# DeltaNet state chain: eight links ahead of the rounds, in a bank of its own

## What was changed

The chain keeps its half banks for the whole step. The k k products and the turned n move out of DA's second half: they use the first half of DA and the second half of DB (NN), and so stand behind the copy of kn and behind the row transposes. Links 0 to 7 stand in the front, between its parts and the shares, which are cut finer; the rounds 0 to 4 have three links each. VectorE does links 1 and 2 of the coming chain between the taps of the v convolution, and two taps of the k convolution move into round 0. ScalarE copies the diagonals of nT before it copies the q projection.

```diff
@@ -635,7 +635,7 @@
 EARLY = ([(m, t, i) for m in range(2) for t in range(2) for i in range(2)]
          + [(2, 0, 0), (2, 0, 1), (2, 1, 0), (2, 1, 1)] + [(m, 2, i) for m in range(3) for i in range(2)]
          + [(3, t, i) for t in range(3) for i in range(2)])
-EARLY_CUTS = (0, 2, 4, 6, 8, 10, 11, 13, 14, 16, 17, 18, 19, 20, 21, 22, 23, 24, 24)
+EARLY_CUTS = (0, 2, 4, 5, 6, 7, 8, 10, 11, 13, 14, 16, 17, 18, 19, 20, 21, 22, 23, 24, 24)
 
 
 LATE_SPLITS = (3, 4)
@@ -676,7 +676,10 @@
         BLOCKS = [slice(0, CHUNK), slice(CHUNK, P)]
 
         ZZ = DC[:, 0:2 * P]
-        QROW = slice(HALF, HALF + P)
+        QROW = slice(2 * P, 3 * P)
+
+
+        NN = (DA[:, 0:HALF], DB[:, HALF:2 * HALF])
         chain_bank = ChainBanks(DA[:, HALF:2 * HALF], DB[:, HALF:2 * HALF])
         s = k.dn = Names()
         s.half_done = sem("dn_half_done")
@@ -757,7 +760,7 @@
 
         PIECES = 5 * KT
 
-        CUTS = (0, 3, 6, 12, 18, 24, 25, 26, 27, 28, 29, 30, 31, 32, 33, 36, 37, 38, PIECES)
+        CUTS = (0, 3, 6, 9, 12, 15, 18, 24, 25, 26, 27, 28, 29, 30, 31, 32, 33, 36, 37, 38, PIECES)
 
         V0_COPIED, V1_COPIED = 1, 3
 
@@ -792,9 +795,11 @@
                 if t == EARLY_TILES - 1 and i == 1:
                     last.then_inc(k.w_used, 1)
 
+
+        FRONT = 8
+
         def slot(r, i):
-
-            return 4 * r + i
+            return FRONT + 3 * r + i if r < 5 else len(LINKS)
 
         def pe_step(pe, g):
             h, b = g + 1, g % 2
@@ -811,47 +816,54 @@
             pe.wait_ge(s.silu_done, 3 * g + 1)
 
             after(pe, k.chain.t_done, 2 * g)
+            pe_link(k, pe, chain_bank, g - 1, 0)
             after(pe, k.chain.o_copied, g - 1)
             for c in range(TT):
                 last = pe.transpose(ch(DB, c), ch(kT[b], c), k.ident[:, :])
             last.then_inc(s.turned, 1)
             pe.wait_ge(s.silu_done, 3 * g + 2)
             pe.transpose(DA[:, 0:P], qT[:, :], k.ident[:, :]).then_inc(s.turned, 1)
+            pe_link(k, pe, chain_bank, g - 1, 1)
             share()
-
-            pe.wait_ge(s.squared, 2 * g + 2)
-            after(pe, k.chain.s_done, UPDATES * (g - 1))
-            for c in range(TT):
-                last = pe.matmul(ch(DA, c), ch(kT[b], c), ch(kT[b], c), start=True, stop=True)
-            last.then_inc(s.kk_done, 1)
+            pe_link(k, pe, chain_bank, g - 1, 2)
             share()
+            pe_link(k, pe, chain_bank, g - 1, 3)
+            share()
 
             pe.wait_ge(s.kn_copied, g + 1)
-            for c in range(OWN_CHUNKS):
-                last = pe.matmul(ch(DB, c), ch(kT[b], FIRST_OWN_CHUNK + c), qT[:, :], start=True, stop=True)
-            last.then_inc(s.qk_done, 1)
-
             pe.wait_ge(s.rows_done, g + 1)
             after(pe, s.z_copied, g)
             for c in range(TT):
                 last = pe.transpose(ch(DC, c), rowA[:, c:c + 1].broadcast_to([P, P]), k.ident[:, :])
             last.then_inc(s.an_rows, 1)
+            for c in range(OWN_CHUNKS):
+                last = pe.matmul(ch(DB, c), ch(kT[b], FIRST_OWN_CHUNK + c), qT[:, :], start=True, stop=True)
+            last.then_inc(s.qk_done, 1)
             pe.matmul(DB[:, QROW], rowQ[:, 0:1].broadcast_to([P, P]), k.ident[:, :], start=True, stop=False)
             for c in range(OWN_CHUNKS):
                 t = FIRST_OWN_CHUNK + c
                 last = pe.matmul(DB[:, QROW], k.gam[:, g, t:t + 1].broadcast_to([P, P]), k.own_place[:, c, :],
                                  start=False, stop=c == OWN_CHUNKS - 1)
             last.then_inc(s.aq_rows, 1)
+            pe_link(k, pe, chain_bank, g - 1, 4)
+            pe.wait_ge(s.squared, 2 * g + 2)
+            for c in range(TT):
+                last = pe.matmul(ch(NN[c // 4], c % 4), ch(kT[b], c), ch(kT[b], c), start=True, stop=True)
+            last.then_inc(s.kk_done, 1)
+            pe_link(k, pe, chain_bank, g - 1, 5)
+            share()
+            pe_link(k, pe, chain_bank, g - 1, 6)
             share()
             pe.wait_ge(s.silu_done, 3 * g + 3)
             pe.wait_ge(s.x1_ready, 2 * g + 2)
             for c in range(TT):
                 last = pe.transpose(ch(DC, c), ch(vT, c), k.ident[:, :])
             last.then_inc(s.turned, 1)
+            pe_link(k, pe, chain_bank, g - 1, 7)
             for c in range(TT):
                 if c % 4 == 0:
                     pe.wait_ge(s.nT_done, 2 * g + c // 4 + 1)
-                last = pe.transpose(ch(DA, c), ch(nT[b], c), k.ident[:, :])
+                last = pe.transpose(ch(NN[c // 4], c % 4), ch(nT[b], c), k.ident[:, :])
                 if c % 4 == 3:
                     last.then_inc(s.n_turned, 1)
             share()
@@ -896,7 +908,6 @@
                 last.then_inc(s.p_turned, 1)
                 pe_link(k, pe, chain_bank, g - 1, slot(r, 2))
                 share()
-                pe_link(k, pe, chain_bank, g - 1, slot(r, 3))
 
             for j in range(2):
                 pe.wait_ge(s.dT_added, 10 * g + 8 + j + 1)
@@ -1014,6 +1025,7 @@
 
         def act_step(act, g):
             h, b = g + 1, g % 2
+            act_link(k, act, chain_bank, g - 1, 0)
             act.wait_ge(s.turned, 3 * g + 1)
             after(act, s.w_done, g)
             act.activation(x1[:, :], DB[:, :], ACT.Square).then_inc(s.squared, 1)
@@ -1024,6 +1036,7 @@
             act.wait_ge(s.ssq_done, g + 1)
             act.wait_ge(s.squared, 2 * g + 2)
             act.activation(st[:, :], st[:, :], ACT.Ln, bias=k.eps_rms[:, :]).then_inc(s.ln_done, 1)
+            act_link(k, act, chain_bank, g - 1, 3)
             act.wait_ge(s.rows_done, g + 1)
             act.activation(kde[:, :], kde[:, :], ACT.Exp).then_inc(s.kde_done, 1)
             copy_proj(act, h, K, 0)
@@ -1041,7 +1054,7 @@
             n = P // OWN_CHUNKS
             for c in range(OWN_CHUNKS):
                 o = slice(c * n, (c + 1) * n)
-                last = act.activation(qd[b][:, c, o], DB[:, HALF + c * n:HALF + (c + 1) * n], ACT.Exp)
+                last = act.activation(qd[b][:, c, o], DB[:, QROW][:, o], ACT.Exp)
             last.then_inc(s.aq_exp, 1)
             for j in range(2):
                 o = slice(j * HALF, (j + 1) * HALF)
@@ -1049,16 +1062,17 @@
                 act.activation(x1[:, o], x1[:, o], ACT.Exp).then_inc(s.x1_exp, 1)
             act.wait_ge(s.x2_ready, g + 1)
             act.activation(x2[b][:, :, :], x2[b][:, :, :], ACT.Exp).then_inc(s.x2_exp, 1)
+            act_link(k, act, chain_bank, g - 1, 6)
             copy_proj(act, h, K, 1)
             if g == 0:
                 act.wait_ge(s.zeros, 2)
             for j in range(2):
 
                 act.wait_ge(s.n_turned, 2 * g + j + 1)
-                n = tiles(DA[:, :])
-                act.activation(diag(p_full, 0, j), diag(n, 0, j), ACT.Copy)
-                act.activation(diag(p_full, 1, j), diag(n, 1, j), ACT.Copy)
-                act.activation(no[BLOCKS[1], 4 * j:4 * j + 4, :], n[BLOCKS[1], 4 * j:4 * j + 4, BLOCKS[0]], ACT.Copy).then_inc(s.n_copied, 1)
+                n = tiles(NN[j])
+                act.activation(diag(p_full, 0, j), diag(n, 0, 0), ACT.Copy)
+                act.activation(diag(p_full, 1, j), diag(n, 1, 0), ACT.Copy)
+                act.activation(no[BLOCKS[1], 4 * j:4 * j + 4, :], n[BLOCKS[1], :, BLOCKS[0]], ACT.Copy).then_inc(s.n_copied, 1)
             if h == HEADS:
                 round_unit(k, act, V_UNITS + 3)
             for r in range(6):
@@ -1074,7 +1088,6 @@
                     act.wait_ge(s.p_turned, 5 * g + r + 1)
                     for j in range(2):
                         spread_p(lambda out, src: act.activation(out, src, ACT.Copy), 0, blocks=(j,))
-                        act_link(k, act, chain_bank, g - 1, slot(r, 2 + j))
                 if r == 0:
                     split_round(act, unit(h, 2))
                 elif r == V0_COPIED:
@@ -1092,12 +1105,12 @@
                 act.activation(d11[BLOCKS[j], :, :], DD[j][0:CHUNK, 0:2 * P].rearrange("p (c n) -> p c n", n=CHUNK),
                                ACT.Copy).then_inc(s.d_copied, 1)
             act_chain_end(k, act, chain_bank, g - 1)
-            copy_proj(act, h, Q, 0)
             for j in range(2):
 
                 act.wait_ge(s.dT_added, 10 * g + 8 + j + 1)
                 act.activation(diag(tiles(nT[b][:, :]), 0, j), half(1, j, 0), ACT.Copy)
                 act.activation(diag(tiles(nT[b][:, :]), 1, j), half(1, j, 1), ACT.Copy).then_inc(k.chain.t_diagonal, 1)
+            copy_proj(act, h, Q, 0)
             silu(act, h, Q)
 
         def dve_step(dve, g):
@@ -1118,10 +1131,12 @@
                                      op1=ALU.subtract).then_inc(s.colb, 1)
             dve.wait_ge(s.colb, g + 1)
             dve.tensor_tensor(kde[:, :], colB[:, :], k.gtot[:, g, :], ALU.add).then_inc(s.rows_done, 1)
+            dve_link(k, dve, chain_bank, g - 1, 4)
             if h == HEADS:
                 rest_unit(k, dve, V_UNITS + 2)
             else:
                 split_rest(dve, unit(h, 1))
```

(27 more changed lines are left out.)

## The program it belongs to

```python
n = -jnp.einsum('bhncd,bhnsd->bhncs', kb, k) * dec_strict
t = unit_lower_inverse(n)          # t = t + t @ p, p = p @ p, repeated
u = jnp.einsum('bhncs,bhnsd->bhncd', t, v * beta[..., None])
w = jnp.einsum('bhncs,bhnsd->bhncd', t, kb * jnp.exp(gam)[..., None])
qk = jnp.einsum('bhncd,bhnsd->bhncs', q, k) * dec_incl
def step(state, xs):
    u_n, w_n, qk_n, qd_n, kd_n, gt_n = xs
    v_new = u_n - jnp.einsum('bhcd,bhde->bhce', w_n, state)
    o_n = jnp.einsum('bhcd,bhde->bhce', qd_n, state) + jnp.einsum('bhcs,bhse->bhce', qk_n, v_new)
    state = gt_n[..., None, None] * state + jnp.einsum('bhcd,bhce->bhde', kd_n, v_new)
    return state, o_n
```

## Where the time went without the edit

| | before |
|---|---|
| median of 3 runs | 907.25 us |
| the profiled execution | 915.45 us, span 914.4 us |
| TensorE busy | 872.2 us, 95% of the span |
| VectorE, ScalarE busy | 621.6 us (68%), 506.6 us (55%) |
| TensorE busy from 272 to 327 us | 54.56 of 55 us |
| VectorE there | 37.56 us |
| ScalarE there | 29.84 us |
| granted TensorE clock there | 1.00 |

### One profiled run, no edit

How to read it: one execution, slowest core, us unless ns; L and a number is a source line. 1 busy time by engine, 2 the same in 40 slices (tenths; PEclk the granted TensorE clock), 3 DMA queues, 4 the chain that set the end, 5 groups by cost and what they waited for, 6 DMA issues and landing times.

```text
span 914.4 us, 16164 instructions; the slowest of 8 cores (907.9 to 914.4 us)
## 1 busy us (share of the span) xinstructions
PE 872.2 (95%) x5072; PEld 744.5 (81%) x5072; DVE 621.6 (68%) x981; ACT 506.6 (55%) x912; POOL 49.5 (5%) x63
## 2 busy tenths in 40 slices
PE   5999999999999999999799999999999999799996
PEld 4887888888888888888687889886887998588885
DVE  4456675856768576675746656759957954778877
ACT  5254555546455554555534275548775764657564
POOL 1020020201102020020200000000000000000000
PEclk9999999999999999999999999999999889988888
DMA  8410101100010010002112258537769995599990
GB/s 260 148 29 19 48 24 27 44 24 25 24 48 24 24 47 22 27 24 65 53 31 85 92 150 248 176 125 231 230 199 302 331 332 193 161 285 323 325 326 30
DMA packets 34113, 118.47 MB, mean 130 GB/s; under 512 B 4208, under 2 KB 5616, under 8 KB 34032
## 3 DMA queue, kind: packets, MB, share of 16 engines
q1 hardware_dynamic: 33024, 113.78, 39.1%
q0 software_dynamic: 1008, 3.67, 1.4%
HBM read 116.91 MB, written 0.52 MB: 128 GB/s over the span
## 4 chain that ended last, share of the span: by engine, by line
PE 90%; DVE 4%; issue 2%; ACT 2%; DMA 1%; DVEq 0%; ACTq 0%; SPq 0%
PE PP L232 7%; PE PP L234 7%; PE PP L233 7%; PE PP L253 6%; PE PP L255 6%; PE PP L254 6%; PE DA L882 4%; PE DB L882 3%; PE ai_p L234 2%; PE ai_p L232 2%; PE ai_p L233 2%; PE DC L895 2%; PE DA L562 2%; PE SC L253 2%; PE ai_p L253 2%
## 5 line engine op out<-in xcount | busy, mean ns | idle before, releaser
L227 DVE TENSOR_TENSOR wlo<-raw,whi 128x1024 fp32r<-128x1024 f32 x114 | 140.0, 1248 | 54.2 <-ACT whi L222 53.1
L222 ACT ACTIVATE whi<-raw 128x1024 fp32r<-128x1024 f32 x114 | 117.7, 1053 | 21.6 <-DMA raw<-in_weights 17.1
L232 PE MATMUL PP<-xh,whi 128*128 128x512 f32 (+2 forms) x320 | 126.5, 395 | 0.7 <-ACTq L1233 0.7
L234 PE MATMUL PP<-xh,wlo 128*128 128x512 f32 (+2 forms) x320 | 116.5, 364 | 0.0
L233 PE MATMUL PP<-xl,whi 128*128 128x512 f32 (+2 forms) x320 | 116.1, 363 | 0.0
L253 PE MATMUL PP<-whi,xh 128*128 128x512 f32 x166 | 72.0, 434 | 2.6 <-DVE wlo L227 1.4
L234 PEld LDWEIGHTS PP<-xh,wlo 128*128 128x128 f32 x320 | 61.2, 191 | 9.8
L255 PE MATMUL PP<-whi,xl 128*128 128x512 f32 x166 | 68.6, 413 | 0.0
L254 PE MATMUL PP<-wlo,xh 128*128 128x512 f32 x166 | 68.6, 413 | 0.0
L232 PEld LDWEIGHTS PP<-xh,whi 128*128 128x128 f32 x320 | 61.8, 193 | 7.3 <-issue 0.8
L233 PEld LDWEIGHTS PP<-xl,whi 128*128 128x128 f32 x320 | 61.7, 193 | 6.0
(11 more groups left out here) (413 smaller groups left out, 2084.5 us busy)
## 6 DMA issues: line engine op xcount, KB each, us to landing
raw<-in_weights SPq DMA_DIRECT2D x153, 512.0 KB, 5.4
pr<-in_weights SPq DMA_DIRECT2D x20, 512.0 KB, 7.1
oa<-in_weights SPq DMA_DIRECT2D x10, 512.0 KB, 7.4
qT<-in_weights SPq DMA_DIRECT2D x10, 512.0 KB, 7.3
ga<-in_weights SPq DMA_DIRECT2D x10, 512.0 KB, 6.7
xn<-in_x_frame SPq DMA_DIRECT2D x8, 512.0 KB, 11.8
turned_p<-in_ln_g POOLq DMA_DIRECT2D x3, 512.0 KB, 6.6
turned_p<-in_ln_b POOLq DMA_DIRECT2D x3, 512.0 KB, 7.8
```

The costliest lines, as they stand in the source:

```text
L222: act.activation(split_part(k, u, 0), tiles(k.raw[raw_slot(u)]), ACT.Copy).then_inc(k.w_rounded, 1)
L227: dve.tensor_tensor(split_part(k, u, 1), tiles(k.raw[raw_slot(u)]), split_part(k, u, 0).bitcast(F32), ALU.subtract).then_inc(k.w_split, 1)
L232: pe.matmul(out, w_hi, x_hi, start=first, stop=False)
L234: return pe.matmul(out, w_lo, x_hi, start=False, stop=last)
```

## Timing with the edit

Run time went up by 2.1%.

The changed kernel takes 926.13 us (median of 4 runs, 925.13 to 926.98), the kernel before 907.04 us beside it: 19.1 us more, a ratio of 1.0213 with the interval 1.0196 to 1.0229. It is slower, and outside the predicted range.

The account below looks back on a forecast made before the run. TensorE, busy 54.56 of 55 us, was taken as the bound. Per step 1.2 + 1.6 + 0.2 - 1.3 = 1.7 us, cut to 0.9 us as partly hidden, gave 7 us over eight steps: 914 us, range 904 to 921.

Parts of the forecast that it names:

- the wait at the row transposes: Before the row transposes: TensorE 1.1 us earlier, rows 0.8 us later, 0.73 us slack, so 1.2 us new wait per step.
- Eight links of 0.2 us and two breaks: In the front: eight links of some 0.2 us, 1.6 us per step, plus two more breaks in the projection, 0.2 us.
- 1.3 us back from the rounds: At round boundaries: removing the fourth link returns 0.1 to 0.4 us each, about 1.3 us per step with the last round's two.
- The reason named: Between rounds: the removed link makes room for another wait, as ScalarE's copies of p must land first.
- The step that failed: Whole step: part of the 1.7 us would be hidden, so 0.9 us was taken, 7 us for eight steps.
- the sum of 1.7 us: Whole step: 1.2 us wait, 1.6 us links and 0.2 us breaks, less 1.3 us from the rounds, make 1.7 us more.
- The other side: Boundaries return all removed links and waits, rows undelayed: each step gains 0.7 us, kernel 902 us; faster was given 0.22.

## Review

### Why the prediction was wrong

The direction was right, and the wait at the row transposes was named, but the forecast of 914 us was 12 us too low. The measured loss is 19.1 us.

**Main cause.** To free the second half of DA for the state chain, the change puts the k k products behind VectorE's copy of kn and behind the row transposes, and the q k products behind the row transposes too. There TensorE had had work of about 2.1 us while VectorE and ScalarE finished the rows (the decay terms that the row transposes read), and came 0.73 us after them. Now it waits: 12.0 us in eight waits in the changed kernel, against 0.7 us before. With all eight links put back into the rounds and only this displacement left, the step was still 56.31 us against 54.53 us, 1.78 of the 2.66 us that the change costs per step, and the wait for the rows was 16.0 us. With the links in the rounds, half of the k k products at their old place and the other half ahead of the row transposes, the kernel took 901.49 us against 900.57 us of the kernel before, no difference. The q k products stayed behind the row transposes in it, and their 0.44 us alone fits into the time to spare: what costs is that all of the k k products were moved.

The eight links in the front (a link is one small product of the state chain with the copy or update behind it) are the second cause, and the two costs do not add. In us per step, with 54.53 us for the kernel before:

| | k k products behind the row transposes | ahead of them |
|---|---|---|
| links in the front | 57.19 (the change) | 57.41; 56.58 with room between the links |
| links in the rounds | 56.31 | 55.14; 54.53 with half of the products at their old place |

Where the products stand behind the rows the links add 0.88 us, as part of their time falls into the wait, which shrinks from 1.60 to 1.14 us. Where the products stand ahead, the links cost 2.27 us, or 1.44 us with room. So neither repair alone brings the time back: as long as the links are in the front, the products' place is worth nothing, and 0.61 us with room.

Point by point:

- *A new wait of 1.2 us a step at the row transposes, since TensorE comes 1.1 us earlier and VectorE's two links and the later q copy delay the rows by 0.8 us, with 0.73 us to spare.* The wait came out at 1.14 us in the step read, but by luck, as its terms were off in both directions. Counted from the kT transposes, the first transposes of a step, TensorE reached the row transposes after 9.30 - 1.14 = 8.16 us instead of 9.63 us, 1.47 us earlier. The rows were ready after 285.90 - 276.84 = 9.06 us instead of 279.34 - 270.44 = 8.90 us, only 0.16 us later. And the transposes start 0.24 us after the rows are ready (285.90 to 286.14), so that of the 0.73 us only 0.49 us was to spare: 1.47 + 0.16 - 0.49 = 1.14 us. In the first step, which has no links, the wait was 1.40 us. In the last, where TensorE has less projection work, it was 3.77 us, but there the kernel before already waited three times (1.76, 0.67 and 2.26 us), and TensorE's idle time in this step grew from 6.83 to 7.55 us only.
- *Eight links of 0.2 us and two breaks, 1.8 us, in the front.* Somewhat low. Seven links between the kT transposes and the n transposes cost -0.33 + 3.12 + 0.29 - 1.14 = 1.94 us, and the first, ahead of the kT transposes, 0.22 us: 2.16 us. A lone link takes 0.14 us (280.21 to 280.35), and the first projection product behind it takes 0.32 us (280.35 to 280.67) instead of 0.23 us.
- *1.3 us back from the rounds.* Too much: 0.94 us. The reason named was right: every boundary is now 1.82 us, with TensorE idle for 0.3 us until ScalarE's copies of p land, 7.8 us in 23 waits. Before, the four had been at 1.82, 2.01, 1.83 and 2.13 us; in the two short ones the link had stood in time in which TensorE would have waited anyway, so its removal gave nothing.
- *The step that failed: "part of it will be hidden, and I take 0.9 us" in place of the sum of 1.7 us.* No row stood behind that cut. TensorE was busy for 54.56 of 55 us, so there was nothing for the loss to hide in. The step measured 2.50 us more, and 2.66 us in the mean: of the 1.6 us that the forecast missed in this step, 0.8 us is this cut, from 1.7 to 0.9 us, and 0.8 us lies in the terms of the sum. 1.7 us for eight steps is 13.6 us, or 921 us; the terms mis-sized above (0.36 us of links, 0.36 us of rounds) and 0.36 us at the step's end, part of it link 0, lead on to the 2.5 us. Links and rounds together, taken at 1.8 - 1.3 = 0.5 us, measured 2.16 - 0.94 = 1.22 us.
- *The other side, 902 us, if the boundaries gave everything back and the rows came without delay.* Neither happened.

That the wait is only the first of several was not foreseen. With the k k products ahead of the rows and the links left in the front, the wait for the rows was gone, yet the step stayed at 57.41 us: TensorE waited 0.68 us at link 5 and 0.55 us at link 6 for VectorE. With room between these links it fell to 56.58 us, and the wait moved to the v transposes. What the links would cost with every wait filled was not measured.

The Trainium skill (Trainium Kernel Development and Optimization, Best Practices) says to judge the distance to the roofline by the share of peak arithmetic (MFU) and by how long weight loads (LDWEIGHTS) are busy, and not by matmul busy time. By that rule this stretch was not full, with weight loads busy for 47.91 of 55 us. Here the run of work without gaps mattered more: moving 2.1 us of products out of one place cost time at once.

### What to carry to other kernels

When an engine is busy to 99%, its order of work is what hides the other engines' latencies: before moving a product to another bank, look at which wait it stands ahead of, and subtract its duration from that slack. Where only half of an operand must move, leave the other half where it was; four of eight products at the old place were enough here, with the links in the rounds. Where two moves share one stretch, cross them: undoing one here gave 0.88 or 2.27 us, depending on the other. A sum made from rows should not be cut for hiding unless a row shows idle time to hide in, and a removed piece of work gives back nothing where the engine would have waited at that point.

### What the runs showed of the hardware

VectorE's split of a weight unit (two inputs of 128x1024) took 3.25 us in the changed kernel, and 1.52 us in the same place before. GpSimd's product of the same size started 0.2 us ahead of it, at 288.80 us, and ended at 291.16; the split ended at 292.25, 1.09 us later, and alone it takes 1.22 us. It was held until GpSimd was done. The Trainium skill (SBUF — State Buffer, SBUF: two separate sides) calls the port pair of these two engines an exclusive lock that whoever starts first keeps for its whole instruction; the trace agrees. The timelines of the kernel before:

```profile
279.78 1.90 POOL L1205 TENSOR_TENSOR dn_kn<-dn_kn,dn_kde 128x1024 f32<-128x1024 f32 x1 [48.56 <-ACT dn_kde L1028]
282.44 2.59 POOL L1207 TENSOR_TENSOR dn_kbg<-dn_kbg,kT 128x1024 f32<-128x1024 f32 x1 [0.76 <-ACT dn_kbg L1037]
```

```profile
281.24 1.52 DVE L227 TENSOR_TENSOR wlo<-raw,whi 128x1024 fp32r<-128x1024 f32 x1 [1.90 <-ACT whi L222]
```

There the split started ahead of this product, at 281.24 us against 282.44, and behind an earlier one that ended at 281.68. It ended at 282.76, again 1.08 us later, and now GpSimd's product, which began while the split ran, took 2.59 us instead of 2.36. What caused the swap is the link put ahead of the split, for which VectorE waited 2.84 us; with the links behind the split it took 1.52 us again. With the k k products ahead of the rows and this link still ahead of the split, the split took 2.99 us (289.54 to 292.53), and TensorE paid for it: the update of link 5 stands behind the split, and TensorE waited 0.55 us for it at link 6.

The last step shows what a longer wait goes with. TensorE's timeline of the kernel after, and its window (busy us of the engines, granted clock, DMA share, GB/s):

```profile
458.17 1.94 PE L837 MATMUL DC<-ident,dn_rowA 128*128 128x128 f32 x8 [3.77 <-DVE dn_kde L1133]
```

```profile
458.00:464.00 6.00, 5.83 (x28) 5.86 (x29) 1.14 (x2) 2.63 (x6) 4.46 (x3) 0.50 0.01 3
```

After 3.77 us without work the eight transposes took 1.94 us instead of 1.06 us, and the granted clock of these 6 us is 0.50, the level of 1.2 GHz. It was back at 1.00 from 464.2 to 474.3 us, after TensorE had worked again, and at 0.50 once more from 474.5 to 481.1 us, behind waits of 0.91 and 1.41 us. The Trainium skill (TensorE: Matmul & The Clock Gate, What's actually happening) says that the idle state is the throttled one and that activity releases it; the trace agrees. The kernel before, with its three waits in the last step, was at 0.50 from 449.5 to 452.9 us only. On core 0 of the changed kernel, with the same 3.77 us of waiting, the last step had a mean clock of 0.94 and took 54.36 us, on the core shown 0.88 and 58.14 us, with TensorE idle for 7.57 and 7.55 us. The waits of 1.14 us in the other steps left the clock at 1.00.
